# Modulating and turning the tokens in three groups in place of two

**Profiler page.** The page is one execution under the profiler, slowest core; times in us unless marked ns, Lnnn a source line. Parts: engine busy times, 40 slices in busy tenths (PEclk is TensorE's granted clock), DMA queues, the critical chain, the costliest instruction groups (busy, mean ns, idle before and its releaser), DMA issues.

```text
span 628.2 us, 6013 instructions; the slowest of 8 cores (619.4 to 628.2 us)
## 1 busy us (share of the span) xinstructions
PE 469.3 (75%) x1892; PEld 234.5 (37%) x1892; DVE 372.1 (59%) x997; ACT 168.7 (27%) x402; POOL 124.4 (20%) x139
## 2 busy tenths in 40 slices
PE   2468899997998667677696687687766777577765
PEld 0037655554555642243252343234322222222322
DVE  0059899987864966555655555555555654444434
ACT  1168542235514121311311311221131121111113
POOL 2000000000000333232232232332323232222200
PEclk9997999999999898898897998888979788988888
DMA  8993988397999699999999999999999999999991
GB/s 226 347 312 118 299 275 251 117 318 278 310 323 336 216 297 345 331 343 343 337 334 343 336 328 347 336 340 332 335 346 340 339 341 340 330 340 340 345 339 71
DMA packets 30289, 191.94 MB, mean 306 GB/s; under 512 B 3313, under 2 KB 3569, under 8 KB 9649
## 3 DMA queue, kind: packets, MB, share of 16 engines
q0 software_dynamic: 18432, 134.23, 62.9%
q1 hardware_dynamic: 11826, 57.34, 28.2%
HBM read 191.03 MB, written 0.52 MB: 305 GB/s over the span
## 4 chain that ended last, share of the span: by engine, by line
DMA 54%; PE 18%; DVE 18%; issue 4%; ACT 3%; SPq 2%; POOL 0%; DVEq 0%; ACTq 0%
DMA ada_reg<-in_peer_uv,idx 44%; PE ps L843 10%; DMA wide_reg<-in_w_in_t 5%; DVE conv_reg L1205 5%; DMA wide_reg<-in_peer_uv,idx 4%; DVE macc L1191 2%; PE ps L758 2%; DMA ada_reg<-in_w_ada 2%; DVE wide_reg L1132 2%; DVE wide_reg L1512 1%; DVE wide_reg L1154 1%; PE ps L818 1%; PE ps L610 1%; SPq L497 1%; PE ps L743 1%
## 5 line engine op out<-in xcount | busy, mean ns | idle before, releaser
L1512 DVE CUSTOM_DVE_ANT_0 wide_reg<-wide_reg,ps 128x1024 f32<-128x1024 f32 x63 | 77.0, 1222 | 86.5 <-DMA wide_reg<-in_peer_uv,idx 86.5
L1108 POOL DMA_INDIRECT ada_reg<-in_peer_uv,idx x52 | 48.9, 940 | 310.6 <-DVE idx L1452 207.2
L1512 DVE CUSTOM_DVE_ANT_0 wide_reg<-ada_reg,ps 128x1024 f32<-128x1024 f32 x52 | 63.5, 1221 | 67.6 <-DMA ada_reg<-in_peer_uv,idx 67.4
L1057 ACT ACTIVATE conv_reg<-conv_reg 128x2 f32<-128x2 f32 (+1 forms) x65 | 13.3, 205 | 292.9 <-DVE conv_reg L1512 292.9
L843 PE MATMUL ps<-ada_reg,conv_reg 128*128 128x512 f32 x112 | 60.2, 687 | 32.3 <-ACT conv_reg L1051 30.9
L843 PE MATMUL ps<-wide_reg,conv_reg 128*128 128x512 f32 x120 | 68.4, 719 | 20.2 <-ACT conv_reg L1051 20.2
L1108 POOL DMA_INDIRECT wide_reg<-in_peer_uv,idx x63 | 59.0, 937 | 113.7 <-PE ps L843 112.3
L843 PE MATMUL ps<-wide_reg 128*128 128x512 f32 x132 | 69.7, 677 | 14.7 <-ACT wide_reg L1051 14.7
L610 PE MATMUL ps<-wide_reg 128*128 128x158 bf16 (+2 forms) x480 | 56.7, 281 | 7.1 <-DVE wide_reg L1154 4.2
L843 PE MATMUL ps<-ada_reg,wide_reg 128*128 128x512 f32 x96 | 44.2, 603 | 15.9 <-ACT wide_reg L1051 15.9
L843 PEld LDWEIGHTS ps<-wide_reg 128*128 128x128 f32 x132 | 28.5, 222 | 56.6 <-issue 34.7
(11 more groups left out here) (206 smaller groups left out, 554.9 us busy)
## 6 DMA issues: line engine op xcount, KB each, us to landing
ada_reg<-in_w_ada SPq DMA_DIRECT2D x20, 1024.0 KB, 9.2
wide_reg<-in_w_in_t SPq DMA_DIRECT2D x20, 512.0 KB, 6.7
wide_reg<-in_w_out SPq DMA_DIRECT2D x4, 1024.0 KB, 14.1
qkv_reg<-in_wq_t SPq DMA_DIRECT2D x4, 1024.0 KB, 22.0
slab_reg<-in_xs SPq DMA_DIRECT2D x6, 512.0 KB, 23.1
qkv_reg<-in_w_ada SPq DMA_DIRECT2D x3, 1024.0 KB, 22.4
slab_reg<-in_wq_t SPq DMA_DIRECT2D x3, 1024.0 KB, 13.2
slab_reg<-in_bias SPq DMA_DIRECT2D x5, 288.0 KB, 8.1
```

The costliest lines, as they stand in the source:

```text
L1057: nc.scalar.activation(gelu[:, cols], dots[:, cols], ACT.Gelu_apprx_tanh).then_inc(gelu_done, 1)
L1108: pool.indirect_dma_start(uv_buf[n % PAIR_BUFS], None, io["peer_uv"], bass.IndirectOffsetOnAxis(ap=idx[:, n:n + 1], axis=0)).then_inc(uv_i ...
L1512: nc.vector.tensor_tensor_reduce(prod, uv_buf[n % PAIR_BUFS][:, 0:D], banks(Y_BANKS), 1.0, 0.0, ALU.mult, ALU.add, dots[:, n:n + 1]).then_ ...
```

**Starting point.**

| | before |
|---|---|
| median of 3 runs | 629.68 us (628.04 to 649.7) |
| profiled execution, own time | 630.0 us |
| its span on the slowest core | 628.2 us |
| spans of the 8 cores | 619.4 to 628.2 us |
| VectorE busy | 372.1 us (59%) |
| TensorE busy | 469.3 us (75%) |
| ScalarE busy | 168.7 us (27%) |
| DMA, mean rate | 306 GB/s |
| DMA rate in slices 1 to 6 (15.7 us each) | 226, 347, 312, 118, 299, 275 GB/s |
| chain that ended last | DMA 54%, PE 18%, DVE 18% |

**Computes.**

```python
mod = silu(c) @ w_ada + b_ada                      # 6 vectors of 1024; likewise from c_ctx for the context
h_lat = rms_norm(x, g_pre_mix) * (1 + sc1) + sh1   # latent tokens, modulated with c
h_ctx = rms_norm(ctx, g_pre_mix) * (1 + csc1) + csh1
p_lat = h_lat @ w_in                               # 1024 -> conv gate and value, q, k, v
conv = silu(layer_norm(depthwise_conv31(a * sigmoid(gate))))
na   = neighbourhood_attention(q, k, v, k_ctx, v_ctx, rpb)
x = x + gt1 * rms_norm(concat(conv, na) @ w_out, g_post_mix)
# then PEER: 8 heads pick 16 of 16384 experts per token and gather their rows of peer_u and peer_v
```

**Patch.** The 832 columns are cut into 256, 256 and 320 in place of 384 and 448. There are 24 turns in place of 16; they stand after the conv tiles 0 to 5 in place of 1 to 4. The sync engine loads two token tiles ahead of the conv weights in place of three (`first = groups[0][1] // P`). The second and the third group are squared and normalised one behind the other, both ahead of the first conv tile's work in the ScalarE and VectorE programs.

```diff
-        groups = [(0, 3 * P), (3 * P, KEYS - 3 * P)]
-        turns = [(g, k) for g in range(2) for k in range(KD)]
+        groups = [(0, 2 * P), (2 * P, 2 * P), (4 * P, KEYS - 4 * P)]
+        turns = [(g, k) for g in range(len(groups)) for k in range(KD)]
...
-        TURNS_AFTER = {1: (8, 9), 2: (10, 11), 3: (12, 13), 4: (14, 15)}
+        TURNS_AFTER = {0: (8, 9, 10), 1: (11, 12, 13), 2: (14, 15, 16), 3: (17, 18, 19), 4: (20, 21), 5: (22, 23)}
...
                 if n % KD == 0:
-                    pe.wait_ge(xn_done, groups[0][1] // P if g == 0 else TT)
+                    pe.wait_ge(xn_done, -(-sum(groups[g]) // P))
...
-                spans = [(0, 0, width)] if g == 0 else [(0, 0, LAT - c0), (1, LAT - c0, width)]
+                spans = [(0, 0, width)] if c0 + width <= LAT else [(0, 0, LAT - c0), (1, LAT - c0, width)]
...
             for n in range(KD):
                 modulate(n)
-            squares(1)
+            for g in range(1, len(groups)):
+                squares(g)
...
             split_weights(2)
-            normalise_tokens(1)
+            for g in range(1, len(groups)):
+                normalise_tokens(g)
```

**Outcome.** About level: a run takes 0.44% more time than it did.

The kernel takes 631.74 us (median of 11 runs, 630.31 to 651.14) where it took 629.67 us (11 runs). The ratio is 1.0044 with a 95% interval of 1.0029 to 1.006: slower by 2.1 us at the medians, less than 2%, but clear of noise. A few executions of either kernel ran near 650 us in a disturbed state of the chip; the ratios leave them out, so the ratio stands for 2.8 us where the medians differ by 2.1.

What follows compares the result with a forecast made beforehand. VectorE's program order was taken to bound the kernel from 40 to 75 us; a 3.2 us lead would be lost and the taps start 1 to 3 us later, giving 629.7 + 1.5 = 631.2 us, range 627.5 to 635.

Steps and rivals of the forecast that it cites:

- The loads and narrower turns start the first projection 3.2 us earlier: Before the first projection: one token tile fewer ahead of the modulation weights, 1.6 us, and eight narrower turns, 1.6 us.
- A price of 1.6 us: Loads ahead of the modulation weights: one 0.5 MB token tile no longer lies before them, 1.6 us at 312 GB/s.
- 24 turns cost VectorE 2.6 us more than 16: VectorE's turns of tokens: 24 narrower turns cost 18.1 us in place of 15.5 us for 16.
- The lead is lost in the handshake of squares and normalising: Second group's squares: ScalarE waits for VectorE, then VectorE stands idle; last normalising ends near 55.6 us, the lead not kept.
- The split that frees the critical load comes 2.5 us later, and part of that is absorbed by the queued load: Weight-tile split in the chain before the taps: about 2.5 us later than 65.96 us, partly absorbed by a queued 6.05 us load.
- the 1 to 3 us forecast: Start of the depthwise convolution's taps: 1 to 3 us later than in the kernel before.
- Attention, routing and gathering follow the taps one for one: After the taps: attention, routing and gathering follow their 1 to 3 us delay, no work removed later; sum 629.7 + 1.5 us.
- The rival, that late releases would stop overlapping the loads, round after round, and give 636 us: Weight-buffer releases: no overlap with loads, two or three rounds each losing 2 us more, 636 us; no separate chance given.

**Why the prediction came out, and which of its steps did not.**

The main cause of the measured loss (2.1 us at the medians, ratio 1.0044) is VectorE's program order, and it acts in two ways. Three turns of tokens now stand ahead of the split of the fourth weight tile, and the taps of the depthwise convolution begin 2.1 us later on the slowest core (77.9 against 75.8 us). And TensorE runs on at a lower granted clock after its waits on three of the eight cores, where it did on one before, for 1.6 us each; on two of them it had waited 3.3 to 3.4 us for VectorE, where the slowest core before waited 2.3. With the turns moved behind the second conv tile the taps began at 75.4 us and the kernel took 631.04 us, ratio 1.0028; with TensorE also given 1.26 us of idle work (ten transposes of the identity into unused PSUM) in each of its two waits it took 629.69 us, ratio 1.0003. The same work in the kernel before made no difference clear of noise (ratio 0.9999), and in the changed kernel, with the turns left in place, it left 631.31 us, ratio 1.0019. Only the two together gave the loss back: each alone has an interval that overlaps the change's own, so how the loss is shared between them is not settled.

The prediction was 631.2 us, within 627.5 to 635, on the slower side. Point by point:

- *The loads and narrower turns start the first projection 3.2 us earlier.* It started 3.5 us earlier, 46.59 against 50.04 us. With three token tiles loaded first again, the taps came 1.15 us later in the mean of the cores than in the changed kernel and the kernel took 634.41 us, so the part of the lead that the loads give is kept. A price of 1.6 us for it was somewhat too high.
- *24 turns cost VectorE 2.6 us more than 16.* VectorE's busy time rose by 2.5 us. A turn of 256 columns took 0.29 + 0.43 = 0.72 us, as was worked out from turns of 384 and 448. The rows of the kernel before give 0.10 us for 64 columns, so 0.32 us of a turn's two instructions, 0.16 us each, do not depend on its width; that is what finer pieces pay for. The Trainium skill, "VectorE: DVE Perf Modes", in the section on the TRN2 errata, states such a fixed cost for each instruction that reads SBUF, about 150 cycles at 0.96 GHz, which is an estimate of 0.16 us; this trace agrees.
- *The lead is lost in the handshake of squares and normalising.* In sum it was: the last normalising ended at 55.40 us against 55.56. ScalarE stood 2.10 us waiting for VectorE, then VectorE 1.91 us for ScalarE.
- *The split that frees the critical load comes 2.5 us later, and part of that is absorbed by the queued load.* This step failed in both halves, and they nearly cancelled. The split came 1.7 us later, and nothing was absorbed: the load took 6.48 us in place of 6.05, so the taps began 2.1 us later, inside the 1 to 3 us forecast.
- *Attention, routing and gathering follow the taps one for one.* This step failed too. Between the start of its k projections and the first gathering TensorE lost 1.6 us of clock on three cores, and on one in the kernel before: two of the three took 6.0 to 6.1 us for the second scores and the last v projection in place of 4.4, at a granted clock of 0.64 to 0.79 over windows of 3 us on the slowest core, and the third took 35.4 us for the k projections in place of 33.8. The slowest core's first list of experts was 3.6 us late. The end gave back 2.1 us of it: the slowest span grew by 1.5 us. In the mean of all cores the three steps were +1.7 us at the taps, +2.3 at the first list and +1.9 at the end. The prediction named no term for the clock or for the end.

So the total was near in part by luck: a missing loss and a missing gain offset each other. The rival, that late releases would stop overlapping the loads, round after round, and give 636 us, did not happen. A time near it came by another way: with two groups and their turns only moved one tile earlier, VectorE stood 2.29 us waiting for the first turn, the fourth split came 4.6 us late, seven cores of eight lost clock, and the kernel took 635.07 us (ratio 1.0089). That run also rules out that only the number of pieces costs, as it has none more.

Two things stay open. In the kernel before three cores of eight had their ninth weight tile early and began the taps near 73 us; in the changed kernel none began before 74.7. That delay of the early cores stays with the turns moved and TensorE kept busy: the mean span of the eight cores was 625.5 us there, 624.3 in the kernel before and 625.8 in the changed one, and only the slowest core was back at its old time. What holds the early cores back, and whether an even start of the cores' loads matters to the end, was not tried. And no run shows why the gathering gives back a part of a late start; its loads ran at about 338 GB/s in the mean from 230 to 600 us, on every core of every kernel.

**What to carry to other kernels.**

When a piece of work is cut finer so that it can start earlier, look at the first instruction in each engine's program that frees a load, and ask what now stands ahead of it: here a start 3.5 us earlier ended in taps 2.1 us later, with three turns in front of one weight split. A handshake between two in-order engines inside the cut (squares, deviation, normalising) can use up such a lead: here ScalarE and VectorE stood 2.10 and 1.91 us for each other, and the last normalising ended when it had before. And when one engine falls behind another by a microsecond or two, read the granted clock of the waiting engine just after the wait: the delay can cost twice.

**What the runs showed of the hardware.**

The fall of TensorE's granted clock after a wait was not expected, nor that it is a matter of chance from core to core. In the changed kernel it fell after waits of 3.34 and 3.39 us at the second scores and held after 2.65 us or less there; ahead of its k projections it fell on one core after 2.15 us and held on another after 2.37. With the turns moved it fell on three cores after 2.1 us ahead of the k projections, held on two others after 2.13 and 2.63, and fell at the second scores after 2.25 us, while in the kernel before it held on one core after 2.16 us and fell on another after 2.12. A fall is between two levels, half (1.2 GHz) and full (2.4 GHz); readings between are windows that hold some of both. The cost in these falls was about 1.6 us each time: 35.4 to 35.7 in place of 33.8 to 34.0 us for the k projections, 6.0 to 6.1 in place of 4.4 us for the scores with the projection behind them. The Trainium skill, "TensorE: Matmul & The Clock Gate", Part 1, says that the array's clock is gated to half or full rate by how busy it has lately been; the traces agree, as every fall in these two places stands behind a wait. Ten idle transposes in each wait, 1.26 us, made a fall rarer and did not rule it out: without them the clock fell in these two places on 8 of the 24 cores of three kernels (the one before, the changed one, the one with the turns moved) in their profiled executions, with them on 1 of 24, in the kernel before, after 2.10 us of wait behind the idle work.

A load asked for earlier landed hardly earlier: with the turns moved, the buffer of the ninth weight tile was freed 1.2 us earlier than before the change on the slowest core, and the tile's split began at 72.67 us, against 72.97.
